# Gate and group norm of an RWKV-7 layer: roots in two halves, gate products in four banks, three VectorE operations a tile

**Profiler page.** How to read it: one execution, slowest core, us unless ns; L and a number is a source line. 1 busy time by engine, 2 the same in 40 slices (tenths; PEclk the granted TensorE clock), 3 DMA queues, 4 the chain that set the end, 5 groups by cost and what they waited for, 6 DMA issues and landing times. The chain is left out here.

```text
span 2599.1 us, 37653 instructions
## 1 busy us (share of the span) xinstructions
PE 2349.4 (90%) x12894; PEld 1773.4 (68%) x12894; DVE 1520.1 (58%) x2455; ACT 1165.3 (45%) x1810; POOL 101.6 (4%) x138
## 2 busy tenths in 40 slices
PE   7998999998899999789997889299999999999938
PEld 2445999992478888544655544299888988898813
DVE  6563565654334432320137763389988998899842
ACT  7401434330044431111005660278888888888710
POOL 0000000000100000000000001100000000000020
PEclk9998999996999999889999999599999999999959
DMA  3110000002023333312231000499999999999741
GB/s 150 65 65 1 1 2 1 1 1 122 17 89 97 97 97 97 130 57 69 95 97 65 1 1 13 156 360 358 358 348 353 361 357 346 354 364 353 280 153 65
DMA packets 97911, 389.58 MB, mean 150 GB/s; under 512 B 11488, under 2 KB 12000, under 8 KB 93664
## 3 DMA queue, kind: packets, MB, share of 16 engines
q1 hardware_dynamic: 91904, 367.95, 39.0%
q0 software_dynamic: 5920, 20.46, 2.2%
HBM read 374.20 MB, written 12.07 MB: 149 GB/s over the span
## 5 line engine op out<-in xcount | busy, mean ns | idle before, releaser
L2076 DVE TENSOR_TENSOR moe_lo<-moe_raw,moe_hi 128x1024 fp32r<-128x1024 f32 x506 | 605.4, 1221 | 86.0 <-ACT moe_hi L2030 84.1
L2030 ACT ACTIVATE moe_hi<-moe_raw 128x1024 fp32r<-128x1024 f32 x506 | 532.5, 1059 | 126.6 <-PE bank L2021 64.5
L2003 PE MATMUL bank<-moe_hi,moe_gh 128*128 128x256 f32 x1320 | 376.3, 285 | 24.7 <-DVE moe_h L2085 16.2
L2004 PE MATMUL bank<-moe_lo,moe_gh 128*128 128x256 f32 x1320 | 371.8, 282 | 0.0
L2005 PE MATMUL bank<-moe_hi,moe_gl 128*128 128x256 f32 x1320 | 371.5, 281 | 0.0
L2003 PEld LDWEIGHTS bank<-moe_hi,moe_gh 128*128 128x128 f32 x1320 | 249.6, 189 | 31.4 <-DVE moe_h L2085 22.0
L2004 PEld LDWEIGHTS bank<-moe_lo,moe_gh 128*128 128x128 f32 x1320 | 249.7, 189 | 0.6
L2005 PEld LDWEIGHTS bank<-moe_hi,moe_gl 128*128 128x128 f32 x1320 | 249.8, 189 | 0.0
L1065 DVE TENSOR_TENSOR ffn_lo<-ffn_raw,ffn_hi 128x1024 fp32r<-128x1024 f32 x66 | 80.9, 1226 | 205.5 <-ACT ffn_hi L1036 205.5
L1036 ACT ACTIVATE ffn_hi<-ffn_raw 128x1024 fp32r<-128x1024 f32 x66 | 70.0, 1061 | 192.8 <-PE bank L1012 103.8
L463 PE MATMUL bank<-slot_a 128*128 128x128 f32 (+1 forms) x1088 | 147.2, 279 | 0.0
(11 more groups left out here) (324 smaller groups left out, 3970.9 us busy)
## 6 DMA issues: line engine op xcount, KB each, us to landing
moe_raw<-in_m_up SPq DMA_DIRECT2D x341, 512.0 KB, 5.7
moe_raw<-in_m_down SPq DMA_DIRECT2D x165, 512.0 KB, 6.2
ffn_raw<-in_w_up SPq DMA_DIRECT2D x44, 512.0 KB, 3.7
slot_a<-in_w_rkv SPq DMA_DIRECT2D x6, 2048.0 KB, 7.7
ffn_raw<-in_w_down SPq DMA_DIRECT2D x22, 512.0 KB, 3.5
rows_y<-moe_y POOLq DMA_DIRECT2D x15, 512.0 KB, 6.8
slot_b<-in_w_kv SPq DMA_DIRECT2D x6, 1024.0 KB, 4.9
slot_a<-in_w_o_a SPq DMA_DIRECT2D x2, 2048.0 KB, 11.2
```

What stands on the lines that cost most here:

```text
L2003: pe.matmul(out, gh[:, cols], wh[:, w], start=first, stop=False)
L2004: pe.matmul(out, gh[:, cols], wl[:, w], start=False, stop=False)
L2030: act.activation(hi[u % RING][:, :], raw[u % RING][:, :], ACT.Copy).then_inc(s["hi"], 1)
L2076: dve.tensor_tensor(lo[u % RING][:, :], raw[u % RING][:, :], f32(hi[u % RING][:, :]), ALU.subtract).then_inc(s["lo"], 1)
```

**Old kernel.**

- time, median of 3 runs: 2599.3 us (2599.16 to 2602.85)
- the profiled execution: its time: 2600.79 us
- the profiled execution: its span: 2599.1 us
- TensorE busy in the span: 90%
- VectorE busy: 58%
- ScalarE busy: 45%
- `phase_gate`, first product to last VectorE operation: 587.8 to 642.3 us

**Reference program.**

```python
    g = jax.nn.sigmoid(mix(5) @ g1) @ g2
    ...
    mu_o = jnp.mean(out, -1, keepdims=True)
    var_o = jnp.mean(jnp.square(out - mu_o), -1, keepdims=True)
    out = ((out - mu_o) * lax.rsqrt(var_o + GN_EPS)).reshape(B, T, D) * gn_g + gn_b
    bonus = jnp.sum(r * k * r_k.reshape(H, N).astype(jnp.float32), -1, keepdims=True) * v
    out = out + bonus.reshape(B, T, D)
    return (out * g).astype(x.dtype) @ w_o
```

**Modification.** The sum of squares goes into two banks, one for tiles 0 to 3 and one for tiles 4 to 7, and each half has its own root and reciprocal. Gate products use four banks (4 to 7) and the first three stand before the last part; the spread products use banks 0 and 1. In the last part a tile takes two `scalar_tensor_tensor` and one `tensor_tensor` instead of three `tensor_tensor` and one `tensor_scalar`. On VectorE the first reciprocal stands ahead of the last centring, and the second one behind the second tile of the last part.

```diff
--- before.py
+++ after.py
@@ -744,12 +744,13 @@
 
     nc, io = k.nc, k.io
     s = {n: k.sem("gn_" + n) for n in ("mean", "var", "gate", "centred", "squared", "root", "inverted", "spread",
-                                       "chain", "done")}
+                                       "scaled", "shifted", "done")}
     g2_ready, eps_set = k.sem("g2_ready"), k.sem("eps_set")
     o, y, bon = k.act(R_XT), k.act(3), k.act(R_BON)
     tmp = [k.region(2, j * 2048, 2048).rearrange("p (k t) -> p k t", k=4) for j in range(2)]
     g2 = k.region(5, 0, D)
-    by_head = tmp[0][0:NH, 2, :]
+    by_head = [tmp[j][0:NH, 2, :] for j in range(2)]
+    half = KT // 2
     eps = k.small[:, 1080:1081]
     k.rows = k.kept_sem("rows_ready")
     with nc.Block() as block:
@@ -769,62 +770,100 @@
                     pe.wait_ge(s["centred"], f - 1)
                 pe.matmul(k.bank[f % 2][:, :], k.c("bones"), o[:, f, :], start=True, stop=True).then_inc(s["mean"], 1)
 
+            def var(f):
+                pe.wait_ge(s["squared"], f + 1)
+                pe.matmul(k.bank[2 + f // half][0:NH, :], k.c("pick")[:, f * NH:(f + 1) * NH], tmp[f % 2][:, 1, :],
+                          start=f % half == 0, stop=f % half == half - 1).then_inc(s["var"], 1)
+
             def gate(f):
+                if f >= 4:
+                    pe.wait_ge(s["done"], f - 3)
+                pe.matmul(k.bank[4 + f % 4][:, :], g2[:, f * P:(f + 1) * P], k.sgate, start=True,
+                          stop=True).then_inc(s["gate"], 1)
+
+            def spread(f):
+                pe.wait_ge(s["inverted"], f // half + 1)
                 if f >= 2:
-                    pe.wait_ge(s["done"], f - 1)
-                pe.matmul(k.bank[3 + f % 2][:, :], g2[:, f * P:(f + 1) * P], k.sgate, start=True,
-                          stop=True).then_inc(s["gate"], 1)
+                    pe.wait_ge(s["scaled"], f - 1)
+                else:
+                    pe.wait_ge(s["centred"], KT)
+                pe.matmul(k.bank[f % 2][:, :], k.c("spread")[0:NH, f * P:(f + 1) * P], by_head[f // half], start=True,
+                          stop=True).then_inc(s["spread"], 1)
 
             mean(0)
-            for f in range(KT):
-                if f + 1 < KT:
-                    mean(f + 1)
-                pe.wait_ge(s["squared"], f + 1)
-                pe.matmul(k.bank[2][0:NH, :], k.c("pick")[:, f * NH:(f + 1) * NH], tmp[f % 2][:, 1, :], start=f == 0,
-                          stop=f == KT - 1).then_inc(s["var"], 1)
-            pe.wait_ge(g2_ready, 16)
-            gate(0)
+            mean(1)
+            for f in range(KT - 2):
+                var(f)
+                mean(f + 2)
+                if f == half - 1:
+                    pe.wait_ge(g2_ready, 16)
+                    gate(0)
+            var(KT - 2)
             gate(1)
-            pe.wait_ge(s["inverted"], 1)
-            for f in range(KT):
-                if f >= 2:
-                    gate(f)
-                pe.matmul(k.bank[5 + f % 2][:, :], k.c("spread")[0:NH, f * P:(f + 1) * P], by_head, start=True,
-                          stop=True).then_inc(s["spread"], 1)
+            var(KT - 1)
+            gate(2)
+            spread(0)
+            gate(3)
+            spread(1)
+            for f in range(2, KT):
+                spread(f)
+                if f + 2 < KT:
+                    gate(f + 2)
 
         @block.scalar
         def _(act):
-            act.wait_ge(eps_set, 1)
-            for f in range(KT):
+            def square(f):
                 act.wait_ge(s["centred"], f + 1)
                 if f >= 2:
                     act.wait_ge(s["var"], f - 1)
                 act.activation(tmp[f % 2][:, 1, :], y[:, f, :], ACT.Square).then_inc(s["squared"], 1)
-            act.wait_ge(s["var"], KT)
-            act.activation(by_head, k.bank[2][0:NH, :], ACT.Sqrt, bias=eps[0:NH, :],
-                           scale=1.0 / DH).then_inc(s["root"], 1)
+
+            def root(j):
+                act.wait_ge(s["var"], half * (j + 1))
+                act.activation(by_head[j], k.bank[2 + j][0:NH, :], ACT.Sqrt, bias=eps[0:NH, :],
+                               scale=1.0 / DH).then_inc(s["root"], 1)
+
+            act.wait_ge(eps_set, 1)
+            for f in range(half + 1):
+                square(f)
+            root(0)
+            for f in range(half + 1, KT):
+                square(f)
+            root(1)
 
         @block.vector
         def _(dve):
-            dve.memset(eps, GN_EPS).then_inc(eps_set, 1)
-            for f in range(KT):
+            def centre(f):
                 dve.wait_ge(s["mean"], f + 1)
                 dve.scalar_tensor_tensor(out=y[:, f, :], in0=k.bank[f % 2][:, :], scalar=-1.0 / DH, in1=o[:, f, :],
                                          op0=ALU.mult, op1=ALU.add).then_inc(s["centred"], 1)
 
-            dve.wait_ge(s["root"], 1)
-            dve.reciprocal(by_head, by_head).then_inc(s["inverted"], 1)
-            for f in range(KT):
+            def invert(j):
+                dve.wait_ge(s["root"], j + 1)
+                dve.reciprocal(by_head[j], by_head[j]).then_inc(s["inverted"], 1)
+
+            def finish(f):
                 t = tmp[f % 2][:, 0, :]
                 dve.wait_ge(s["spread"], f + 1)
-                dve.tensor_tensor(t, y[:, f, :], k.bank[5 + f % 2][:, :], ALU.mult).then_inc(s["chain"], 1)
-                dve.wait_ge(s["chain"], 3 * f + 1)
-                dve.tensor_scalar(t, t, k.v("gn_g", f), k.v("gn_b", f), ALU.mult, ALU.add).then_inc(s["chain"], 1)
-                dve.wait_ge(s["chain"], 3 * f + 2)
-                dve.tensor_tensor(t, t, bon[:, f, :], ALU.add).then_inc(s["chain"], 1)
-                dve.wait_ge(s["chain"], 3 * f + 3)
+                dve.scalar_tensor_tensor(out=t, in0=y[:, f, :], scalar=k.v("gn_g", f), in1=k.bank[f % 2][:, :],
+                                         op0=ALU.mult, op1=ALU.mult).then_inc(s["scaled"], 1)
+                dve.wait_ge(s["scaled"], f + 1)
+                dve.scalar_tensor_tensor(out=t, in0=t, scalar=k.v("gn_b", f), in1=bon[:, f, :], op0=ALU.add,
+                                         op1=ALU.add).then_inc(s["shifted"], 1)
+                dve.wait_ge(s["shifted"], f + 1)
                 dve.wait_ge(s["gate"], f + 1)
-                dve.tensor_tensor(y[:, f, :], t, k.bank[3 + f % 2][:, :], ALU.mult).then_inc(s["done"], 1)
+                dve.tensor_tensor(y[:, f, :], t, k.bank[4 + f % 4][:, :], ALU.mult).then_inc(s["done"], 1)
+
+            dve.memset(eps, GN_EPS).then_inc(eps_set, 1)
+            for f in range(KT - 1):
+                centre(f)
+            invert(0)
+            centre(KT - 1)
+            finish(0)
+            finish(1)
+            invert(1)
+            for f in range(2, KT):
+                finish(f)
 
 
 def phase_out_norm(k, tag, lhs, weights, kts, X, gain, shift, XT=None, nxt=(), rows=0, load=None, before=None):
```

**Outcome.** The edit hardly moved the run time (-0.31%).

| | before | after |
|---|---|---|
| time, median | 2599.9 us (10 runs) | 2592.07 us (10 runs) |
| ratio after to before | | 0.9969, 95% interval 0.996 to 0.9979 |
| span of the profiled execution | 2599.1 us | 2589.0 us |
| first product of the stage to first operation of the last part | 24.8 us | 23.0 us |
| last part: first VectorE operation to the end of the last | 29.6 us | 22.9 us |

The kernel became 8.1 us faster (2599.9 x 0.0031, interval 5.5 to 10.4). The ratio leaves out one slow execution of each kernel, 3104.3 and 3091.2 us, which the medians include. The profiled pair shows 8.6 us in the stage (54.77 to 46.20).

The account below looks back on a forecast made before the run. The prediction took TensorE's alternating gate and spread products at low clock to bound the last part, 4.0 us a tile; ending it at 634 instead of 642.28 saves about 8 us, giving 2591.3 us, range 2588.5 to 2595.5.

Parts of the forecast that it names:

- the first part keeps its pace: Stage's first part: two TensorE products a tile, about a microsecond each, set the pace; one inserted gate product costs 1.0 us.
- nothing is won in the middle: Root and reciprocal stretch: inverting the first half earlier delays the last centring by 3.3 us; last part starts about 612.5.
- if VectorE sets the pace: Last part: eight tiles take 16.8 us, the second reciprocal adds 3.4; end near 632.7.
- if the low clock stays: Last part: four spreads and two gates behind the second reciprocal need 12 us instead of about 8.4; end near 635.
- the two cases: Last part's end: 632.7 with VectorE setting the pace, 635 with TensorE's clock staying low; the forecast took 634.
- about 8 us reach the end whole: Behind the stage: TensorE goes straight on with the output product, so the stage's gain of about 8 us reaches the end.
- The feared side: Around both reciprocals: clock falls at the first, products cost 2 us, stage ends near 639, kernel takes 2600 us.

**Why the prediction was right, and where its terms were off.**

Main cause. The kernel before ended this stage with eight tiles that each need a gate product, a spread product and four VectorE operations. TensorE's granted clock was at its low level there (1.2 GHz), so that a product took 2.0 us and a tile 4.0 us, while VectorE needs 2.63. Twelve products of the last part ran at the low clock; after the change it was six, and VectorE's waits for TensorE inside the last part went from 8.0 to 2.1 us. That the clock is the cause, and not the waits of the alternation, is shown by the kernel before with nothing changed but extra products that nobody reads: kept full, TensorE kept its clock of 1.00, and the last part fell from 29.6 to 21.1 us, the kernel to 0.9965 of its time. The Trainium skill, "TensorE: Matmul & The Clock Gate", section "What's actually happening", states that "the default state is throttled, and activity releases the throttle"; this case agrees, with 29.6 us for less work and 21.1 for more.

What each part of the change gave, in the last part of one profile each: three operations instead of four 0.9 us by themselves (twelve products at the low clock), the four gate banks 2.5 us by themselves (twelve), both together 5.0 us (about ten), and the split of the root 1.7 us on top (six), with the part starting 0.5 us sooner. In time, the operations alone gave nothing (ratio 1.0), the banks alone at most 0.2% (0.999), and both together 0.9976 (0.9964 to 0.9988), which cannot be told from the 0.9969 of the whole change. So that the split of the root pays is shown in the profiles only. The fewer operations count only where TensorE is not what a tile waits for.

Point by point:

- The forecast said that the first part keeps its pace and pays 1.0 us for a gate product among its sums. That product cost about a microsecond, but the clock rose earlier than in the profile before, which gave back 1.3 us and hid it. The same earlier rise is in three of five further kernels that keep the old order of sums and squares (23.5 us to the last part, the other two 24.7 and 24.9), so it is put down to the execution and not to the change.
- It said that nothing is won in the middle, since the first reciprocal delays the last centring by 3.3 us. Nearly right: the last part began 1.8 us sooner relative to the stage's start, of which 0.5 us are the change's. The 1.3 us of the clock are luck of the profiled execution.
- It said that the last part, from a start at 612.5 us, would end near 632.7 if VectorE sets the pace (20.2 us) and near 635 if the low clock stays (22.5 us), and took 634 (21.5 us). Measured were 22.9 us. What held the last part up was named rightly, four spreads and two gates behind the second reciprocal at the low clock; the term mis-sized was the end taken between the two cases, where the clock was low for all six products. The two operations with a scalar took 0.75 us each and not the 0.69 that the row of a similar one gave, 2.17 us a tile and not 2.1. What the forecast did not say is why TensorE should keep the full clock in the first half of the part; with the banks alone it did not (2.08 us a product from the part's start). The end of the part before, 642.3 us, which it called that of the last product, is that of VectorE's last operation; TensorE's last product ended at 639.5.
- It said that about 8 us reach the end whole. The stage became 8.6 us shorter and the kernel 8.1 us faster, so the gain did reach the end. In the profiles the last part gave 6.7 us instead of the 8.1 that were in the sum (29.6 less 21.5), and the earlier start, 1.3 us of it by the clock, made up for that. So in the profiles the stage's total came so near in part by luck; how often the clock rises that early, one profile of each kernel does not show. The output product behind the stage also delivered its first result 9.4 us after its start instead of 10.2.
- The feared side, the clock falling already at the first reciprocal, did not come: TensorE waited 1.2 us there, and the products behind it took 1.1 us.

What stays open is whether filling the wait of the second reciprocal is worth anything in time. With idle products there and in the 1.2 us gap before it the last part took 20.6 us, and the kernel's ratio of 0.9973 (0.9963 to 0.9982) is not better than the change's 0.9969.

**What to carry to other kernels.**

Read the granted clock of a stretch before its waits: a producer (here TensorE) that seems to be slow by its order may be slow by its clock, and the same product then has two lengths in one trace (1.0 and 2.0 us here). When two engines alternate, take away the producer's waits first; fewer operations on the consumer (here VectorE) only lengthen its wait (1.29 to 1.75 us) while the producer sets the pace. Taking the waits away did not yet give back the clock here, so look at it again afterwards. A long operation put into the middle of a pipeline costs its own length (3.3 us here) and may also starve TensorE until its clock falls (a wait of 2.3 us here, and products of 2.0 us behind it), so look for products that can run in its shadow.

**What the runs showed of the hardware.**

The length of one gap of TensorE did not tell whether the clock would fall. In the kernel before, with idle products in its gaps of 2.2 and 1.95 us, the clock still fell near 613 us with TensorE busy (granted 0.59 from 613 to 614 us, busy for 1.00 of 1.00 us), came back, and fell again behind a gap of 0.70 us. With the four gate banks alone it fell one product behind a wait of 1.37 us. In the kernel after the change with its two gaps filled, a product behind a gap of 0.74 us still took 1.09 us. In the kernel before kept full, TensorE was busy for 19.89 of 20.00 us and the clock held through the part; with that the output product, too, delivered its first result 7.2 us after its start instead of 10.2.

A reciprocal over 16 x 512 values takes 3.34 us on VectorE, where a product of 128 x 512 elements takes 0.69, and the split did not shorten it: each half still covers 16 partitions by 512 columns, and took 3.33 us. The Trainium skill, "VectorE: DVE Perf Modes", section "First, the fixed hardware budget", says that the reciprocal is an iterative division with a repeat count of 8; the trace agrees in kind, with a factor of 4.8.
